# The low part of each weight chunk: an adding DMA inside SBUF in place of a subtraction on VectorE

### What does this kernel compute?

```python
def rmsnorm(x, g):
    xf = x.astype(jnp.float32)
    xf = xf * lax.rsqrt(jnp.mean(xf * xf, axis=-1, keepdims=True) + EPS)
    return (xf * g.astype(jnp.float32)).astype(x.dtype)

def first_block(...):                       # x is 1 x 512 x 1024, float32
    for i in range(DEPTH):                  # DEPTH = 2
        h = rms_norm(x, norm_g[i])
        if i % N_MIXERS == 0:               # linear recurrence, width 1536
            x = x + lru_mixer(h, ...)
        else:                               # attention with forget gates, 16 heads of 64
            x = x + fox_mixer(h, ...)
    return rms_norm(x, final_g)

def hybrid_layer(x, ...):                   # second block: two of these
    h = rmsnorm(x, norm_mix)
    proj = h @ w_in                         # 1024 x 8192
    cb, cc, cu, q, k, v, g, ga, gb = jnp.split(proj, split_points, axis=-1)
    y_conv = short_conv_mixer(cb, cc, cu, conv_w, w_conv_out)
    y_ret = retention_mixer(q, k, v, g, positions, ret_norm, w_ret_out)
    merged = jax.nn.sigmoid(ga) * y_conv + jax.nn.sigmoid(gb) * y_ret
    x = x + merged @ w_o
    h2 = rmsnorm(x, norm_mlp)
    return x + jnp.square(jax.nn.relu(h2 @ w_up)) @ w_down    # 1024 x 4096, 4096 x 1024
```

### What was edited?

ScalarE, after the rounded copy into `w_hi`, makes a second pass over the same chunk with `scale=-1.0`, which writes the negated rounded copy into `w_lo`. GpSimd then issues a DMA with `accum_op=ALU.add` from `w_raw` to `w_lo` read as float32, so that `w_lo` becomes `w_raw - w_hi`. TensorE and the next load of the slot wait for that DMA, by one semaphore for each slot. VectorE's subtraction goes, except for the first three chunks. The two transfers that GpSimd's queue issued before, the decay table and the positions, are issued by ScalarE's queue instead, in the step `trig`.

```diff
--- before.py
+++ after.py
@@ -99,6 +99,7 @@
 A_WORDS = A_TAIL + RH * SEQ + 2 * SEQ
 
 RATES_V = 16
+HALVED = 3
 MEMSETS, CONSTS = 4, 6
 WARM = 10
 MAGIC = float(1.5 * 2 ** 23)
@@ -479,6 +480,7 @@
         x_in = [sem(f"x_in{k}") for k in range(DT)]
         decay_in = sem("decay_in")
         raw_loaded = [sem(f"raw_loaded{i}") for i in range(RING)]
+        lo_in = [sem(f"lo_in{i}") for i in range(RING)]
         hi_ready = sem("hi_ready")
         lo_ready = sem("lo_ready")
         chunk_used = sem("chunk_used")
@@ -516,6 +518,10 @@
             own = 4 * (T.fixed["turn"] % 2)
             return bank[own], bank[own + 1]
 
+        def adds(c):
+
+            return c // RING + (c % RING >= HALVED)
+
         def wait(eng, s, value):
 
             if not isinstance(value, int) or value > 0:
@@ -539,14 +545,20 @@
             sp.dma_start(ident[:, :], consts[:, K_IDENT:K_IDENT + P]).then_inc(inputs_in, 16)
             sp.dma_start(junk[:, :], consts[:, K_MASK:K_MASK + P]).then_inc(inputs_in, 16)
             rounds = (n_chunks + AHEAD) // RING
-            with sp.Fori(1, rounds) as r:
+            for c in range(RING, 2 * RING):
+                if c - RING < HALVED:
+                    sp.wait_ge(lo_ready, c - RING + 1)
+                else:
+                    sp.wait_ge(lo_in[c % RING], 16 * adds(c - RING))
+                sp.dma_start(w_raw[:, c % RING, :], stream[c, :, :]).then_inc(raw_loaded[c % RING], 16)
+            with sp.Fori(2, rounds) as r:
                 for slot in range(RING):
 
-                    sp.wait_ge(lo_ready, r * RING + (slot - RING + 1))
+                    sp.wait_ge(lo_in[slot], r * 16 + 16 * (adds(slot) - 1))
                     sp.dma_start(w_raw[:, slot, :], stream[r * RING + slot, :, :])\
                         .then_inc(raw_loaded[slot], 16)
             for c in range(rounds * RING, n_chunks + AHEAD):
-                sp.wait_ge(lo_ready, c - RING + 1)
+                sp.wait_ge(lo_in[c % RING], 16 * adds(c - RING))
                 sp.dma_start(w_raw[:, c % RING, :], stream[c, :, :]).then_inc(raw_loaded[c % RING], 16)
             for k in range(DT):
                 sp.wait_ge(out_ready, k + 1)
@@ -556,17 +568,11 @@
 
         @block.gpsimd
         def _(pool):
-            T = Tally()
-            for item in steps:
-                if isinstance(item, Step) and item.kind == "trig":
-
-
-                    pool.wait_ge(o_copied, HEADS // 2)
-                    pool.dma_start(decay, consts[:, K_DECAY:K_DECAY + RH * SEQ]
-                                   .rearrange("p (a b) -> p a b", a=RH)).then_inc(decay_in, 16)
-                    pool.dma_start(sin_t.bitcast(I32), positions.partition_broadcast(P)).then_inc(decay_in, 16)
-                for k, v in delta(item).items():
-                    T.fixed[k] += v
+            for c in range(HALVED, n_chunks):
+                slot = c % RING
+                pool.wait_ge(hi_ready, c + 1)
+                pool.dma_start(w_lo[:, slot, :].bitcast(F32), w_raw[:, slot, :], accum_op=ALU.add)\
+                    .then_inc(lo_in[slot], 16)
 
 
         @block.tensor
@@ -590,6 +596,17 @@
                 if T.fresh_raw_sum:
                     pe.wait_ge(raw_sum_read, 1)
                     T.fresh_raw_sum = False
+
+            def remainder_ready(plus=0):
+
+                at = T.fixed["chunk"] + plus
+                if not T.loops and at < HALVED:
+                    pe.wait_ge(lo_ready, at + 1)
+                    return
+                done = 16 * adds(at)
+                for _, var, per in T.loops:
+                    done = var * (16 * per["chunk"] // RING) + done
+                pe.wait_ge(lo_in[at % RING], done)
 
             def bank_free(step, n):
 
@@ -620,7 +637,7 @@
                     if leading:
                         first_tile()
                     else:
-                        pe.wait_ge(lo_ready, T.value("chunk", c + 1))
+                        remainder_ready(c)
                     if step.args.get("apart") and c == step.chunks - 1:
                         bank_by_bank(slot, set_, [tile(k_at + KT * c + kt) for kt in range(KT)])
                         continue
@@ -732,7 +749,7 @@
                 set_ = begin_turn()
 
                 pe.wait_ge(a_lo, T.mark["xc", b])
-                pe.wait_ge(lo_ready, T.value("chunk", 1))
+                remainder_ready()
                 for n in range(4):
                     blk, which = n // 2, n % 2
                     w = slice((2 * which + blk) * P, (2 * which + blk) * P + P)
@@ -974,7 +991,8 @@
                     for _, var, per in T.loops:
                         loaded = var * (16 * per["chunk"] // RING) + loaded
                     act.wait_ge(raw_loaded[slot], loaded)
-                    A.activation(w_hi[:, slot, :], w_raw[:, slot, :], ACT.Copy).then_inc(hi_ready, 1)
+                    A.activation(w_hi[:, slot, :], w_raw[:, slot, :], ACT.Copy)
+                    A.activation(w_lo[:, slot, :], w_raw[:, slot, :], ACT.Copy, scale=-1.0).then_inc(hi_ready, 1)
 
             def join(step):
 
@@ -1242,6 +1260,11 @@
                 take_root()
 
             def trig(step):
+
+                act.wait_ge(o_copied, HEADS // 2)
+                act.dma_start(decay, consts[:, K_DECAY:K_DECAY + RH * SEQ]
+                              .rearrange("p (a b) -> p a b", a=RH)).then_inc(decay_in, 16)
+                act.dma_start(sin_t.bitcast(I32), positions.partition_broadcast(P)).then_inc(decay_in, 16)
                 act.wait_ge(vec, T.value("vec", 10))
                 A.activation(sin_t, area(1024, SEQ), ACT.Sin, scale=pcol[:, 1:2]).then_inc(act_out, 1)
                 act.wait_ge(vec, T.value("vec", 19))
@@ -1339,13 +1362,6 @@
         def _(dve):
             T = Tally()
             V = nc.vector
-
-            def split_ahead(step, which=slice(None)):
-                for n, slot in list(split_slots(T, step))[which]:
-
-                    dve.wait_ge(hi_ready, T.value("chunk", n + 1))
-                    V.tensor_tensor(w_lo[:, slot, :], w_raw[:, slot, :], w_hi[:, slot, :].bitcast(F32),
-                                    ALU.subtract).then_inc(lo_ready, 1)
 
             def join(step):
 
@@ -1957,15 +1973,11 @@
                      "cb": cb_step, "ga": ga_step, "merge": merge, "up": up, "final": final}
 
             def emit(step):
-                closing = step.args.get("part") == "close" and step.kind in ("x", "lru_gate", "residual")
-                split_ahead(step, slice(0, step.chunks - 1 if closing else None))
                 if step.kind in kinds and step.args.get("part") != "open":
                     join(step)
                     if step.args["stats"]:
                         statistics(step)
                     kinds[step.kind](step)
-                if closing:
-                    split_ahead(step, slice(step.chunks - 1, None))
 
             T.walk(dve, steps, emit)
```

### What did one profiled run look like?

One profiled execution on the slowest core, in us unless ns is written; L12 is line 12 of the kernel. 1 busy time (PEld: TensorE's weight loads), 2 busy tenths in 40 slices (PEclk: granted clock), 3 DMA queues, 4 the chain that ended last, 5 costly groups with the idle time before them and its releaser, 6 DMA issues.

```text
span 2257.8 us, 27684 instructions
## 1 busy us (share of the span) xinstructions
PE 2240.3 (99%) x10100; PEld 1838.7 (81%) x10110; DVE 1277.7 (57%) x1818; ACT 818.6 (36%) x1125; POOL 1.4 (0%) x6
## 2 busy tenths in 40 slices
PE   9999999999999999999999999999999999999998
PEld 8788878778888888888888888888888888888886
DVE  8878785768555344656444455554335555543545
ACT  6676473635333212224222223333212233222222
POOL 0000000000000000000000000000000000000000
PEclk9999999999999999999999999999999999999999
DMA  5233212123222222232232322222222223222222
GB/s 182 94 103 105 90 55 88 57 80 105 82 75 94 94 94 102 94 102 89 99 103 84 105 100 94 75 75 94 93 99 97 90 100 100 93 94 103 94 102 75
DMA packets 59507, 211.62 MB, mean 94 GB/s; under 512 B 6736, under 2 KB 7120, under 8 KB 59280
## 3 DMA queue, kind: packets, MB, share of 16 engines
q1 hardware_dynamic: 59040, 208.83, 27.3%
q0 software_dynamic: 224, 1.31, 0.2%
q10 hardware_dynamic: 144, 0.12, 0.0%
HBM read 208.14 MB, written 2.10 MB: 93 GB/s over the span
## 4 chain that ended last, share of the span: by engine, by line
PE 88%; DVE 1%; ACT 1%; issue 0%; DVEq 0%; ACTq 0%
PE bank L654 26%; PE bank L656 26%; PE bank L655 26%; PE bank L649 2%; PE bank L651 2%; PE bank L650 2%; PE bank L895 2%; PE bank L834 1%; PE bank L884 1%; PE bank L826 1%; ACT arena L1193 0%; PE bank L807 0%; PE bank L808 0%; DVE x L1575 0%; PE bank L906 0%
## 5 line engine op out<-in xcount | busy, mean ns | idle before, releaser
L1347 DVE TENSOR_TENSOR w_lo<-w_raw,w_hi 128x1024 fp32r<-128x1024 f32 x387 | 467.6, 1223 | 766.1 <-ACT w_hi L977 765.2
L977 ACT ACTIVATE w_hi<-w_raw 128x1024 fp32r<-128x1024 f32 x387 | 404.0, 1057 | 933.7 <-PE bank L656 904.8
L654 PE MATMUL bank<-h_hi,w_hi 128*128 128x512 f32 x1788 | 700.7, 392 | 4.1 <-DVE arena L1382 2.0
L656 PE MATMUL bank<-h_hi,w_lo 128*128 128x512 f32 x1788 | 695.9, 389 | 0.0
L655 PE MATMUL bank<-h_lo,w_hi 128*128 128x512 f32 x1788 | 695.7, 389 | 0.0
L654 PE MATMUL bank<-y_hi,w_hi 128*128 128x512 f32 x1048 | 407.9, 389 | 1.6 <-DVE w_lo L1347 1.3
L656 PE MATMUL bank<-y_hi,w_lo 128*128 128x512 f32 x1048 | 407.7, 389 | 0.0
L655 PE MATMUL bank<-y_lo,w_hi 128*128 128x512 f32 x1048 | 407.7, 389 | 0.0
L654 PEld LDWEIGHTS bank<-h_hi,w_hi 128*128 128x128 f32 x1788 | 335.6, 188 | 76.9 <-DVE w_lo L1347 4.9
L655 PEld LDWEIGHTS bank<-h_lo,w_hi 128*128 128x128 f32 x1788 | 335.7, 188 | 71.0 <-issue 1.7
L656 PEld LDWEIGHTS bank<-h_hi,w_lo 128*128 128x128 f32 x1788 | 335.6, 188 | 69.9
(11 more groups left out here) (222 smaller groups left out, 1403.4 us busy)
## 6 DMA issues: line engine op xcount, KB each, us to landing
w_raw<-in_stream SPq DMA_DIRECT2D x389, 512.0 KB, 3.3
x<-in_x_t SPq DMA_DIRECT2D x8, 256.0 KB, 6.6
out_t<-x SPq DMA_DIRECT2D x8, 256.0 KB, 2.2
arena<-in_consts POOLq DMA_DIRECT2D x1, 1024.0 KB, 5.2
w_raw<-in_stream SPq DMA_DIRECT2D x2, 256.0 KB, 4.6
arena<-in_positions POOLq DMA_DIRECT2D x1, 256.0 KB, 6.1
vec_t<-in_vecs ACTq DMA_DIRECT2D x1, 112.5 KB, 3.1
ident<-in_consts SPq DMA_DIRECT2D x1, 64.0 KB, 6.7
```

The costliest lines, as they stand in the source:

```text
L654: pe.matmul(out, w_hi[:, slot, w], a_h, start=first, stop=False)
L656: mm = pe.matmul(out, w_lo[:, slot, w], a_h, start=False, stop=last)
L977: A.activation(w_hi[:, slot, :], w_raw[:, slot, :], ACT.Copy).then_inc(hi_ready, 1)
L1347: V.tensor_tensor(w_lo[:, slot, :], w_raw[:, slot, :], w_hi[:, slot, :].bitcast(F32), ALU.subtract).then_inc(lo_ready, 1)
```

### What were the times without the change?

| | before |
|---|---|
| time, median of 2 | 2259.71 us (2259.41 to 2260.01) |
| span of the profiled execution | 2257.8 us |
| TensorE (PE) busy | 2240.3 us, 99%, 10100 instructions |
| TensorE weight loads (PEld) busy | 1838.7 us, 81% |
| VectorE (DVE) busy | 1277.7 us, 57%, 1818 instructions |
| ScalarE (ACT) busy | 818.6 us, 36%, 1125 instructions |
| GpSimd (POOL) busy | 1.4 us, 6 instructions |
| read from HBM | 208.14 MB |

### What was predicted before the run?

TensorE was taken to bound the kernel. From 2259.7 us, plus 8 for the longer first 226 us, minus 2 of idle won back elsewhere, it forecast about 2265 us, range 2250 to 2420.

### Faster or slower?

New time over old: 1.0131, so slower.

| | before | after |
|---|---|---|
| time, median | 2259.71 us (2259.41 to 2260.01) | 2289.77 us (2289.75 to 2289.78) |
| ratio after / before | | 1.0131, 95% interval 1.0102 to 1.0161 |
| span of the profiled execution | 2257.8 us | 2288.0 us |
| TensorE / VectorE / ScalarE / GpSimd busy | 2240.3 / 1277.7 / 818.6 / 1.4 us | 2252.7 / 821.3 / 1182.0 / 330.7 us |

The change costs 30 us, 1.3%. It is slower by more than the measurement is uncertain, and within 2%.

A forecast was written before the change was run, and what follows sets the result against it.

The forecast's parts named there:

- the rival: Every chunk: three engine passes per add, 6.3 us against 5.8, TensorE always waiting, about 2455 us; slower by over 2%: 0.37.
- its expected case: Whole kernel: first 226 us 4 to 12 us longer, 2 us of idle won back elsewhere, about 2265 us.
- TensorE bounds the kernel: Whole kernel: TensorE busy 2240.3 of 2257.8 us, so relieving VectorE returns at most 17.5 us; over 2% faster: 0.01.
- The add costs two passes of the DMA engines: Each chunk: reading both operands doubles the load's 1.6 us to 3.2, together 4.8 of 5.8 us.
- The add lands in about 5.2 us: Each chunk: landing time taken from GpSimd's 1024 KB transfer, as many bytes as the add's two operands.
- About 10 us of slack: Long uniform part: three chunks' lead is 17.3 us, passes and add use 7.3, so TensorE does not wait.
- The first mixer pays for ScalarE's load: First 226 us: ScalarE's second pass, partly offset by VectorE's relief, makes them 4 to 12 us longer.
- 56 of 57 us: First mixer, 113 to 170 us: ScalarE's busy 45.7 us plus 10.5 us for some ten chunks' second passes.
- VectorE's relief: First mixer, 113 to 170 us: about 12 us less VectorE work pays back part of ScalarE's cost.
- 2 us of idle back elsewhere: Outside the first 226 us: TensorE idle won back, put at 2 us.

### Why was the prediction right on the time, and where its mechanism fell short?

The forecast was 2265 us, range 2250 to 2420, slower but within 2% the likeliest; 2289.77 us came out, 30 us slower and within 2%. The direction and the band of 2% were right and the size was too small: plus 5 us was forecast. The 30 us lie inside a range whose upper part only the rival filled, adds that would keep TensorE waiting on every chunk, and that did not occur. By the terms of its expected case the forecast gave 4 to 12 us more in the first mixer and 2 us less elsewhere, which 30 us exceed. So the mechanism was right on the place and incomplete on the cost.

**Main cause.** The first mixer cannot bear a second ScalarE pass over each chunk and a late landing of the add together. There ScalarE takes up chunks late, because its queue first holds work that waits for VectorE: at one such place 4.3 us before TensorE ran out of work, where the chunk then needed 6.9 us. The add lands 5.7 us after its issue (median), in place of a 1.2 us subtraction. The second pass holds ScalarE for another 1.04 us a chunk and delays all that stands behind it. In the changed kernel the second mixer's first product started 19.3 us later than before. With the two tables put back on GpSimd's queue and both pieces kept, it started 20.4 us later and the kernel took 2281.1 us, 21 us over the kernel before. With the pass alone (no add) it started 7.9 us later and the kernel took 2266.5, 7 us over. With the add alone (no second pass) it started 1.4 us later and the kernel took 2260.2, 1 us over. With the add kept and the negation made by VectorE instead of ScalarE it started 5.3 us later, though the whole kernel took 2280.0 us, because other chunks came late further on; of the 15 us that this stage got shorter, 8.5 are half clock that did not occur and 6.9 are waits. Halving the bytes of each add, both pieces kept, gave 10 us back.

The two alone make 8 us, together 21, so 13 us are more than the sum. Half of that, 6.8 us, is the clock: with both pieces TensorE lost 8.5 us at half clock, with the pass alone 1.7, with the add alone nothing. The relief of VectorE is in each of these runs and so counts twice in the sum of 8; what it brings without pass or add was not run. TensorE waited only 5.9 us in the kernel before, so by estimate relief alone can give back no more than that, and at least some 7 of the 13 us come from the two together.

**Second cause.** The decay table and positions, moved from GpSimd's to ScalarE's queue, were issued at 510.2 us instead of 474.5, so that VectorE waited 8.5 us for them and the next chunks' splitting was late. Putting them back alone brought 8.7 us.

**Point by point.**

- TensorE bounds the kernel, so a gain over 2% was ruled out: right, TensorE was busy 99% before and 98% after.
- The add costs two passes of the DMA engines, 3.2 us a chunk, 4.8 with the load: right. It measured 2.9 and 4.5 us. The rival that it costs three, which would have made every chunk wait and the kernel take about 2455 us, did not occur: from 1100 to 1700 us TensorE never stopped. The Trainium skill ("Collectives: The Full Stack", section "The bandwidth ceiling") says of collectives between cores that a reducing transfer is slowed by its two source reads, not by the addition, to about half the rate of a copy. The ratio here is near that: 2.9 against 1.6 us for the same 512 KB, 1.8 times, though the 1.6 us are those of a load from HBM, and no run here shows what the second share is spent on.
- The add lands in about 5.2 us, from the table transfer of 1024 KB: close, 5.7 us in the median, 4.5 at least and up to 10.3. That the two transfers would take alike was an analogy, and its closeness is in part luck: the table transfer itself took 6.4 us once the adds ran beside it.
- "About 10 us of slack", so that TensorE does not wait in the long uniform part: borne out, with one wait of 1.0 us between 575 and 1700 us. The step that fell short is that the slack was not reckoned again for the first mixer. There ScalarE takes up chunks late, so little of the lead is left, and each of nine waits there, 15.1 us together, followed the landing of an add.
- The first mixer pays for ScalarE's load, 4 to 12 us: right on the place and in part on the cause, too low in size; the growth was 19 us. ScalarE was not nearly full, as the sum had it (56 of 57 us): it was busy 50.1 of 57. But its extra pass did matter there. Without it the same stage grew by 1.4 us (pass left out) or 5.3 (VectorE negating), and with it but without any add by 7.9. The later landing of the add, missing from this term, made up the rest together with the pass and the clock.
- The clock was not in the sum at all. By estimate 10.8 of the 30 us are TensorE running at half clock after its pauses; the waits themselves grew by 19 us only.
- The moved issues of the two tables stood in the diff and were not priced: 8.7 us.
- VectorE's relief, which was to pay part of the stage's cost and win 2 us of idle back elsewhere, is not seen as a net gain in any run. The kernel before had only about 1 us of TensorE's waits behind the first mixer, at its very end, so little was there to win. VectorE was busy 821 instead of 1278 us and waited for TensorE instead.

### What carries over to other kernels?

A hand-off that is longer than the one it replaces is priced where the producer is latest, not by the mean lead of the ring: look up when the producer takes up the buffer in the tightest stage, and add the new latencies from there. An operation added to the producer also delays what stands behind it in its queue, even where the way of one buffer grows no longer. An added operation and an added latency in one chain have to be priced together, since each alone may cost little. When an experiment moves work between engines, compare stage by stage: the same total can hide a stage that got better and another that got worse. Ask of every line of a diff what it moves in a queue: a transfer that an idle engine had issued at once becomes late behind the in-order work of a busy one.

### What did the runs show of the hardware that was not expected?

- In the changed kernel the five pauses of TensorE of 2.0 to 2.9 us were each followed by 3.4 us at half clock, which cost 1.7 us beyond the pause itself. At the one of 7.7 us the clock stood at half for 6.8 us, 2.4 of them still inside the pause, which cost 2.2 us more. The clock did not fall after every such pause: after a pause of 2.06 us at 24 us in the run of the add alone, and after one of 3.2 us at 171 us in the run of the pass alone, the clock stayed at 1.00.
- Adding DMAs inside SBUF and weight loads together held the 16 DMA engines at 80% for 600 us, at 184 GB/s with each add's bytes counted once, and TensorE never waited. Beside the adds the loads landed in 4.5 us instead of 3.3; at half the add's bytes they landed in 3.4.
- An add of 512 KB landed in 5.7 us and one of 256 KB in 3.4. GpSimd took 0.86 us to issue one of either size. The Trainium skill ("DMA: Bandwidth & Descriptors", Anatomy of one DMA) puts a plain transfer of GpSimd's queue at a fixed 2.0 us plus bytes over 436 GB/s, which makes an estimate of 3.2 us for 512 KB. The add took 2.5 us more than that estimate, so the fit for plain transfers is not to be used for it. The loads before the change, of the other queue, landed in 3.3 us.
